# Feed-forward with seven block products: the mixes' low parts made on VectorE instead of GpSimd, their high parts and the early row moved, and TensorE's wait for the mixes split by block

## The edit

In the feed-forward, `hidden_mix_low` goes from GpSimd's list to VectorE's, between `last_sum_low` and the two sums of the pair after next. ScalarE's `hidden_mix_high` and `early_high` go ahead of the copy of the fourth partial result, and VectorE's `early_low` ahead of `last_sum_low`. TensorE waits for the mixes' low parts one block at a time, in front of the matmuls of the product `diff` that read it, where it waited for all four ahead of the first down pair. GpSimd's 28 unrolled pairs become a loop of 14 rounds of two.

```diff
--- before.py
+++ after.py
@@ -755,11 +755,6 @@
                         pool.wait_ge(sq_used, USED[n] + m - 1)
                     TT(lnv[:], SQUARES[0] if m == 1 else lnv[:], SQUARES[m], ALU.add).then_inc(sq_used, 1)
 
-            def hidden_mix_low(layer, part, m):
-
-                pool.wait_ge(hid_mix_high, mixes_before(layer, part) + m + 1)
-                TT(hid_mix(layer, m, 1), hid_rows, hid_mix(layer, m, 0).bitcast(F32), ALU.subtract).then_inc(hid_mix_low, 1)
-
             def ffn(layer):
                 f0, up, down = layer * FF_PAIRS, START[f"up{layer}"], START[f"down{layer}"]
                 norm = RMS_FF1 if layer else RMS_FF0
@@ -767,11 +762,9 @@
                 pair_low(up, f0, 0)
                 add_squares(norm, 5, KC - 1)
                 pair_low(up, f0 + 1, 1)
-                for n in range(2, FF_PAIRS):
-                    pair_low(up + n // 2, f0 + n, n % 2)
-                    kind, part, k = FF_ORDER[n - 2]
-                    if kind == "up" and part < MIXED_PARTS and k % 2 == 1:
-                        hidden_mix_low(layer, part, k // 2)
+                with pool.Fori(1, FF_PAIRS // 2) as i:
+                    for s in range(2):
+                        pair_low(i + up, i * 2 + (f0 + s), s)
                 lows(down, down + KC // SLOTS)
 
             lows(START["pw2"] + 1, START["up0"])
@@ -1276,17 +1269,17 @@
                         diff_to_high(I1, f + 1, s1)
                     else:
                         w_high(down, 1)
+                    if kind == "down" and k == KC // 2 - 1:
+                        act.wait_ge(tile_done[2 * (1 - s) + 1], up + (n - 1) // 2 + 2)
+                        early_high(part + 1)
+                    if kind == "up" and part < MIXED_PARTS and k % 2 == 1:
+                        hidden_mix_high(f - 1, part, k // 2)
                     copied(f, 4, GATE_ROW[s][:, TH:], UP_ROW[s])
                     if more:
                         last_sum_high(f + 1, s1)
                     if n == 0:
                         rms_finish(norm, bank=NORM_BANK)
                         first_copy(f + 1, I1, s1)
-                    if kind == "down" and k == KC // 2 - 1:
-                        act.wait_ge(tile_done[2 * (1 - s) + 1], up + (n - 1) // 2 + 2)
-                        early_high(part + 1)
-                    if kind == "up" and part < MIXED_PARTS and k % 2 == 1:
-                        hidden_mix_high(f - 1, part, k // 2)
                 kind, part, k = FF_ORDER[-1]
                 w_high(down, 2)
                 silu(I, s)
@@ -2027,6 +2020,11 @@
                         dve.sem_inc(rows_free, 1)
                     rows_taken(s)
 
+                def hidden_mix_low(part, m):
+
+                    dve.wait_ge(hid_mix_high, mixes_before(layer, part) + m + 1)
+                    TT(hid_mix(layer, m, 1), hid_rows, hid_mix(layer, m, 0).bitcast(F32), ALU.subtract).then_inc(hid_mix_low, 1)
+
                 def early_low(part):
 
                     dve.wait_ge(hid_high, high_at(part, 0))
@@ -2052,12 +2050,14 @@
                         last_sum(f + 1, 1 - s)
                     if kind == "up":
                         hidden_low(1 - s, part, k)
+                    if kind == "down" and k == KC // 2 - 1:
+                        early_low(part + 1)
                     if n + 1 < FF_PAIRS:
                         last_sum_low(f + 1, 1 - s)
+                    if kind == "up" and part < MIXED_PARTS and k % 2 == 1:
+                        hidden_mix_low(part, k // 2)
                     if n + 2 < FF_PAIRS:
                         two_sums(up + (n + 2) // 2, f + 2, s)
-                    if kind == "down" and k == KC // 2 - 1:
-                        early_low(part + 1)
                 kind, part, k = FF_ORDER[-1]
                 gate_and_up(FF_PAIRS - 1, part, k)
                 hidden_low((FF_PAIRS - 1) % 2, part, k)
@@ -2565,7 +2565,7 @@
                         "diff": lambda k, h: mix[:, 1, k, h, :], "w22": lambda k, h: mix[:, 2, k, h, :],
                         "sum2": lambda k, h: mix[:, 3, k, h, :]}
 
-            def seven_products(f, I, s, x, lead=None):
+            def seven_products(f, I, s, x, lead=None, mixes=None):
 
                 def input_made(name, k):
 
@@ -2582,6 +2582,8 @@
                     for k in range(k0, k1):
                         if lead is not None:
                             input_made(name, k)
+                        if mixes is not None and name == "diff":
+                            pe.wait_ge(hid_mix_low, mixes + k + 1)
                         w = slice(k * P, (k + 1) * P)
                         mm(out, highs[s][name][:, w], x[name](k, 0), start=start and k == 0, stop=not start, **more)
                         mm(out, highs[s][name][:, w], x[name](k, 1), start=False, stop=not start, **more)
@@ -2639,9 +2641,9 @@
                     for n in range(lead_down // 2 * 2, last_down // 2 * 2 + 2):
                         if n == lead_down:
                             pe.wait_ge(hid_low, mixed_at(layer_n, part + 1, 0))
-                            pe.wait_ge(hid_mix_low, mixes_before(layer_n, part + 1))
                         kind, _, _ = FF_ORDER[n]
-                        seven_products(f0 + n, up + n // 2, n % 2, own_x if kind == "down" else x)
+                        seven_products(f0 + n, up + n // 2, n % 2, own_x if kind == "down" else x,
+                                       mixes=mixes_before(layer_n, part) if n == lead_down else None)
                     at = last_down // 2 + 1
                 quads(at, FF_PAIRS // 2)
                 n = FF_PARTS[-1]
```

## The computation

```python
D_MODEL, SEQ = 1024, 512
D_FF = -(-8 * D_MODEL // (3 * 256)) * 256        # 2816

def swiglu_ffn(x, w_up, w_down):
    gate, up = jnp.split(x @ w_up, 2, axis=-1)
    return (jax.nn.silu(gate) * up) @ w_down

def second_block(x, ...):
    h = x
    for l in range(2):
        ...                                       # convolution or attention
        h = h + swiglu_ffn(rmsnorm(h, norm_ffn[l]), ffn_w_up[l], ffn_w_down[l])
    return rmsnorm(h, norm_final)
```

## Baseline

| | |
|---|---|
| median of 3 runs | 1592.23 us (1591.93 to 1595.01) |
| the profiled execution's own time | 1594.84 us |
| its span | 1593.1 us |
| TensorE (PE) busy | 1548.4 us, 97% of the span |
| weight loads (PEld) | 1376.7 us, 86% |
| VectorE (DVE) | 1138.3 us, 71% |
| ScalarE (ACT) | 881.9 us, 55% |
| GpSimd (POOL) | 883.4 us, 55% |
| chain of waits | PE 74%, DVE 6%, issue 4%, ACT 2%, POOL 2% |
| L761, the mixes' low part on GpSimd | 16 times, 2.75 to 2.81 us each |
| L1246, the mixes' high part on ScalarE | 16 times, 1.06 us each |

### One profiled run, no edit

One profiled execution on the slowest core, in us unless ns is written; L12 is line 12 of the kernel. 1 busy time (PEld: TensorE's weight loads), 2 busy tenths in 40 slices (PEclk: granted clock), 3 DMA queues, 4 the chain that ended last, 5 costly groups with the idle time before them and its releaser, 6 DMA issues.

```text
span 1593.1 us, 28481 instructions
## 1 busy us (share of the span) xinstructions
PE 1548.4 (97%) x10803; PEld 1376.7 (86%) x10803; DVE 1138.3 (71%) x1782; ACT 881.9 (55%) x1480; POOL 883.4 (55%) x523
## 2 busy tenths in 40 slices
PE   6999999999999999999999999999999999999997
PEld 4888888888887878478999999988788899999996
DVE  7887687697697869877666766664666766766655
ACT  4555445455456544476664664554776665565553
POOL 1444444444445439736766776654116677677653
PEclk9999999999999999999999999999999999999999
DMA  9423322322323365612333333353112233332332
GB/s 375 139 93 88 111 93 79 118 92 81 117 92 114 114 129 148 180 53 81 106 93 106 93 106 107 105 173 103 44 41 82 92 106 107 94 105 93 106 118 69
DMA packets 53659, 173.12 MB, mean 109 GB/s; under 512 B 5403, under 2 KB 11580, under 8 KB 53052
## 3 DMA queue, kind: packets, MB, share of 16 engines
q1 hardware_dynamic: 47296, 159.90, 31.6%
q10 hardware_dynamic: 6268, 11.95, 3.3%
HBM read 165.48 MB, written 6.36 MB: 108 GB/s over the span
## 4 chain that ended last, share of the span: by engine, by line
PE 74%; DVE 6%; issue 4%; ACT 2%; POOL 2%; DVEq 0%; ACTq 0%; POOLq 0%
PE gps L2151 8%; PE gps L2153 8%; PE gps L2152 8%; PE gps L2586 8%; PE gps L2588 8%; PE gps L2587 8%; PE aps L2586 4%; PE aps L2587 4%; PE aps L2588 4%; PE gps L2511 2%; PE gps L2209 1%; PE gps L2210 1%; PE gps L2211 1%; POOL w_lo L665 1%; PE aps L2675 1%
## 5 line engine op out<-in xcount | busy, mean ns | idle before, releaser
L665 POOL TENSOR_TENSOR w_lo<-w_raw,w_hi 128x1024 fp32r<-128x1024 f32 x140 | 360.7, 2580 | 472.5 <-ACT w_hi L791 472.4
L2151 PE MATMUL gps<-xa_hi,w_hi 128*128 128x512 f32 x639 | 256.5, 401 | 3.9 <-DVE xa_lo L1453 3.9
L2153 PE MATMUL gps<-xa_hi,w_lo 128*128 128x512 f32 x639 | 249.8, 391 | 0.0
L2152 PE MATMUL gps<-xa_lo,w_hi 128*128 128x512 f32 x639 | 249.8, 391 | 0.0
L791 ACT CAST w_hi<-w_raw 128x1024 fp32r<-128x1024 f32 x140 | 146.3, 1045 | 98.5 <-DMA w_raw<-weights_dram 41.8
L2151 PEld LDWEIGHTS gps<-xa_hi,w_hi 128*128 128x128 f32 x639 | 120.4, 188 | 31.4 <-DVE xa_lo L1453 5.2
L746 POOL TENSOR_TENSOR w_lo<-diff,w_hi 128x512 fp32r<-128x512 f32 x60 | 77.7, 1295 | 124.0 <-ACT w_hi L1117 124.0
L2153 PEld LDWEIGHTS gps<-xa_hi,w_lo 128*128 128x128 f32 x639 | 120.3, 188 | 26.2
L1855 DVE TENSOR_TENSOR sums<-aps,sums 128x512 fp32r<-128x512 f32 x58 | 40.1, 692 | 142.1 <-ACT sums L1111 142.1
L2152 PEld LDWEIGHTS gps<-xa_lo,w_hi 128*128 128x128 f32 x639 | 120.6, 189 | 22.8
L740 POOL TENSOR_TENSOR w_lo<-w_raw,w_hi 128x512 fp32r<-128x512 f32 x60 | 91.0, 1517 | 44.8 <-ACT w_hi L1094 44.8
(11 more groups left out here) (495 smaller groups left out, 5135.4 us busy)
## 6 DMA issues: line engine op xcount, KB each, us to landing
w_raw<-weights_dram SPq DMA_DIRECT2D x268, 512.0 KB, 3.6
ada_w<-ada_in_dram SPq DMA_DIRECT2D x8, 1024.0 KB, 18.5
gates<-ret_tab_dram ACTq DMA_DIRECT2D x4, 1024.0 KB, 6.8
spread<-glu_scratch_dram SPq DMA_DIRECT2D x12, 270.0 KB, 5.1
rel_scratch_dram<-rel_rows ACTq DMA_DIRECT2D x1, 3072.0 KB, 34.6
x<-x_turned_dram SPq DMA_DIRECT2D x2, 1024.0 KB, 7.4
res<-xT_dram ACTq DMA_DIRECT2D x1, 2048.0 KB, 10.6
bias<-rel_scratch_dram ACTq DMA_DIRECT2D x1, 2048.0 KB, 9.5
```

Of the source, the lines that this page charges most:

```text
L665: TT(w_lo[:, j, :], w_raw[:, j, :], w_hi[:, j, :].bitcast(F32), ALU.subtract).then_inc(lo_ready[j], 1)
L2151: mm(gps[:, j, :], w_hi[:, j, w], x[0][:, k, :], start=k == 0, stop=False)
L2152: mm(gps[:, j, :], w_hi[:, j, w], x[1][:, k, :], start=False, stop=False)
L2153: last = mm(gps[:, j, :], w_lo[:, j, w], x[0][:, k, :], start=False, stop=k == blocks - 1)
```

## Timing with the edit

The kernel now needs 0.89% more time.

The changed kernel took 1606.38 us (median of 4 runs, 1605.99 to 1608.01) against 1592.11 us for the kernel before (4 runs): a ratio of 1.0089, 95% interval 1.0077 to 1.0101. It is slower by 14.3 us, 0.4 us outside the range that was given and by twice what was forecast.

The account below looks back on a forecast made before the run. TensorE was taken to bound the feed-forward. New waits of 22.4 us less 15.6 us of gains (12.8 at hand-overs with the clock, 2.8 early row) gave +6.8 us, less a little: 1598 us, range 1582 to 1606.

Parts of the forecast that it names:

- the four hand-overs to the down rows: TensorE waits 1.90 us at each for GpSimd's last mix low part; removing these waits gains 4 x 2.0 us.
- The early row: Early low part stands ahead of the gate's product, TensorE waits 1.23 us; moving it saves 1.4 us per layer, 2.8 us.
- The collision: GpSimd's first low part goes in after VectorE's new operation, delaying sum and gate's product 2.1 us: 1.4 us x 16 = 22.4 us.
- the clock's term of the sum: TensorE's slow stretches behind hand-overs (granted clock 0.60 at one) vanish with the waits: 3 x 1.6 us gained.
- The other side: VectorE runs its sum straight on, GpSimd waits: 6.4 us paid against 15.6, kernel 1583 us; chance of faster 0.38.

## Review

### Why the prediction had the direction and missed the size

The main cause: the low part of the mixes, moved to VectorE, makes a place where GpSimd's next operation (the first low part of a pair of weights) gets in ahead of VectorE's next one (the first sum of that pair). The sum takes 1.79 us instead of 0.70, the gate's product behind it and ScalarE's copy come late, and TensorE waits for the copy in 16 pairs, 20.9 us in all. With GpSimd held back in each pair until the sum was made, and nothing else altered, the sum took 0.69 us, those waits fell to 3.1 us, and the kernel took 1584.8 us, 0.58% less than the kernel before, where the changed one takes 0.89% more.

**TensorE bounds the feed-forward, and it stood 1.90 us at each of the four hand-overs to the down rows: right.** All four waits are gone. Counted from issue to issue a hand-over cost 2.05 us, so 8.2 us were gained, as forecast (8.0), or 8.5 with the second matmul behind each wait, which also came late.

**The early row, 2.8 us forecast: about 2.5 us.** The forecast was that the wait behind the early row's low part would go when that was made earlier in VectorE's list. The wait of 1.23 us is now 0.41, and one of 0.20 is gone, in each layer. The early low part has both inputs in SBUF too and meets GpSimd at its new place as well, where its two operations take 1.31 and 1.41 us; and the sum behind them takes 1.37. In the changed kernel's timelines of VectorE and GpSimd:

```profile
874.92 1.31 DVE L2035 TENSOR_TENSOR hid_bottom<-hbuf,hid_bottom 128x256 fp32r<-128x256 f32 x1 [0.95 <-ACT hid_bottom L1232]
876.26 1.41 DVE L2037 TENSOR_TENSOR hbuf<-hbuf 128x256 f32<-128x256 f32 x1
...
878.41 1.37 DVE L1831 TENSOR_TENSOR aps<-w_raw 128x512 f32<-128x512 f32 x1
```

```profile
874.66 1.29 POOL L746 TENSOR_TENSOR w_lo<-diff,w_hi 128x512 fp32r<-128x512 f32 x1 [2.60 <-ACT w_hi L1110]
875.91 1.48 POOL L748 TENSOR_TENSOR w_lo<-w_raw,w_hi 128x512 fp32r<-128x512 f32 x1
877.93 1.29 POOL L740 TENSOR_TENSOR w_lo<-w_raw,w_hi 128x512 fp32r<-128x512 f32 x1 [0.54 <-ACT w_hi L1087]
```

What leaves the 0.41 us is the sum, not the early operations: with GpSimd held back until the sum was made these still took 1.32 and 1.41 us, the sum (L1832 there) 0.70, and the wait was gone.

```profile
872.24 1.32 DVE L2036 TENSOR_TENSOR hid_bottom<-hbuf,hid_bottom 128x256 fp32r<-128x256 f32 x1 [0.95 <-ACT hid_bottom L1233]
873.59 1.41 DVE L2038 TENSOR_TENSOR hbuf<-hbuf 128x256 f32<-128x256 f32 x1
...
875.73 0.70 DVE L1832 TENSOR_TENSOR aps<-w_raw 128x512 f32<-128x512 f32 x1
```

**The collision, priced at 1.4 us in 16 pairs, 22.4 us in all: right in kind, 2.4 us too small.** The order of events is the one forecast: GpSimd's first low part comes up during the new operation, goes next, and the sum waits. The gate's product came 4.17 us behind the last sum's low part, against 2.17 us before: 2.00 us late, where 2.1 was forecast. From issue to issue 14 pairs lost 1.34 to 1.42 us and two lost 1.93 us, and the matmul behind each wait came another 0.09 us late: 24.8 us.

The Trainium skill, SBUF — State Buffer, section "Who interferes with whom", says that a VectorE instruction with two SBUF inputs contends with a GpSimd instruction that reads SBUF, and that the order of issue decides who blocks. The traces agree in both orders: the sum issued 0.78 us behind a GpSimd operation took 2.20 us, and issued 0.15 us ahead of it took 0.70 us.

**The step that failed is the clock's term of the sum.** The prediction credited 4.8 us for three slow stretches of TensorE's clock behind the hand-over waits, and charged none to the new waits, without a reason. The changed kernel has two stretches of its own (granted clock 0.63 over 4.6 us), about 1.5 us each, so the net gain is only 1.5 us and not 4.8. They stand behind the two waits of 1.77 us, in the pair behind the early row, which the prediction priced like the others. That pair is later because ScalarE, with the cast now ahead of its fourth copy, stood 1.27 us for the hidden row there, against 0.66 us in the other pairs, and the copy and the sum's high part had to stand with it. In these two kernels the waits of 1.18 to 1.46 us were not followed by a stretch, those of 1.77 were, and those of 1.90 were in three of four; two traces of each kernel agree in this.

**The sum again:** 24.8 paid, 8.5 back from hand-overs, 2.5 from the early row, 1.5 from the clock: 12.3 us net, beside 12.5 us measured over the feed-forwards and 6.8 us forecast. So 5.5 us of price were missed: 3.3 by the clock, 2.4 by the collision, 0.3 by the early row, less 0.5 that the hand-overs gave more. The median's 14.3 us holds some 2 us more. A second comparison of the same two kernels gave 1.0069, about 11 us, and the feed-forwards began at 727.5 and 733.1 us in two traces of the changed kernel; what moves the stage ahead of them was not looked into. With the 12.5 us alone the kernel would take 1604.6 us; the rest was not in the prediction and is open.

**The other side,** GpSimd waiting for VectorE with 6.4 us to pay and 1583 us in all, was priced well: with that order enforced in every pair the kernel took 1584.8 us, and the 16 pairs paid about 7.5 us. Both sides of that sum came out larger than forecast, since the enforced order removed some 2.5 us of other waits.

**What each part was worth.** With the low part on GpSimd again and all else as changed (ScalarE's cast, the early row, the waits by block), the 2.4 us operation starts ahead of the sum and the feed-forwards take 631.1 us, no gain on 630.7. With the cast in its old place as well, that is with the early row's moves and the waits by block only, they take 615.2 us and the kernel 1581.4 us, 0.78% less than before. That is 15.5 us in the feed-forwards, beside the 15.6 us that the prediction counted as the gain: the credits were right as long as no new waits stood against them. The kernel with the low part on VectorE and GpSimd held back stands 5.0 us above that (620.2 us). This is not the whole price of VectorE's 1.2 us of work with ScalarE's cast in its new place: the 16 pairs lose about 7.5 us, and the held-back GpSimd gives back 2.5 us elsewhere. Of the 23.0 us between the changed kernel and the one with GpSimd held back, 20.4 belong to the collision in the 16 pairs and the two slow stretches behind it. The loop on GpSimd is in both, so it has no part in this. Whether another place in VectorE's list would be free of both was not tried.

### What to carry to other kernels

Before moving an operation between VectorE and GpSimd, look which operations of the other engine with both inputs in SBUF lie next to its new place, and who will be issued first: here that turned a harmless overlap into 1.1 us on the critical chain, 16 times. An operation whose length in the trace is not its usual one (1.79 for 0.70) tells of such a meeting, and a wait that fixes the order can be cheaper than moving the work. When a forecast counts what a removed wait gave back through the clock, it must count the waits that the change adds by the same rule.

### What the runs showed of the hardware

- When VectorE's operation ended while a GpSimd operation was already waiting for it, GpSimd went first, though VectorE's next operation stood right behind: the sum took 1.78 to 1.80 us in the 16 pairs. The other way round it was the same: the sum, which had waited, went ahead of GpSimd's next operation, which took 1.74 us instead of 1.29.
- GpSimd's 128x1024 subtraction takes 2.40 to 2.42 us where it started first, and 2.75 to 2.81 us where VectorE's sum ran at its start, so its length in the trace of before held a part that was waiting.
- The stretches at the lower clock are no noise here: a mean granted clock of 0.60 to 0.65 over 4.3 to 4.6 us, behind the same waits in both traces of a kernel, about 1.5 us lost in each. The hand-over at 1332 us had the same wait of 1.90 us as the others and no such stretch, in both traces; why is open.
